# The gate z_s of all heads computed in the gate stage of the front instead of once a head in attention

## The chip, the core and the metric

The kernel runs on one core of a Trainium2 chip. Time is device microseconds of one execution. Five engines matter: TensorE (PE; its weight loads are the row PEld), VectorE (DVE), ScalarE (ACT), GpSimd (POOL), and SyncE (SP), which issues every transfer. The kernel is written engine by engine: each engine runs its instructions in the order in which the program has them, and waits on counters (semaphores) that other engines raise.

## The reference, cut to what matters

One layer of a hybrid encoder on 1,040 prompt rows (16 of them learned "meta" rows) and 8 x 16 sample rows, D = 1024, 8 heads of 128. All of it is float32.

```python
p = rmsnorm(x) @ w_in + b_in          # ten parts of 1024 columns
b, c, h, z_c, q, k, v, z_s, g_c, g_s = split(p)
y_c = silu(z_c) * (b * causal_conv3(c * h))
# per head: q, k normed; z = q.k / sqrt(d); beta = sigmoid(z)
# A[t,s] = beta[t,s] * prod_{s<j<t} (1 - beta[t,j]),  s < t
y_s = silu(z_s) * (A @ v)             # sample rows also see 512 cached k, v
m   = sigmoid(g_c) * (y_c @ w_conv_o) + sigmoid(g_s) * (y_s @ w_sb_o)
x   = x + m @ w_o
```

## The kernel before, in words

Every float32 product with a weight is made of three reduced-precision products (`split_product`, L64 to 73: high by high, low by high, high by low). A weight tile of 128 columns is therefore loaded raw, rounded on ACT (`split_hi`, L148) and its rest taken on POOL (`split_lo`, L153). One product of a tile with a chunk of 384 rows is 8 x 3 = 24 matmuls; the 1,152 live rows are three chunks (`CHL`).

The program has these stages, in this order:

- **Norm and convolution branch** (`front`, L174 on): x normed, turned and split into `x_hi`, `x_lo`; then 8 blocks of four weight tiles (C, h, B, z_c).
- **Gate stage of the front** (`two_blocks` on each engine: SP L298, PE L438, ACT L526, DVE L651): 8 blocks of three weight tiles, g_c, then w_conv_o, then g_s, on three PSUM banks (`g_banks`). ACT takes the sigmoids into `gate_c` and `gates_out`, DVE multiplies g_c with the product of w_conv_o. Both results of a block go to DRAM.
- **Attention** (L748 on): one pass per head, two heads per round of a loop, the last two heads written out after it. A head has slots. Slot 0 makes the scores of the first unit of 128 query rows (`scores`, L1027), turns two blocks of cached keys (`turn_cache`, L1049) and scores them (`cache_scores`, L1056). Slots 1 to 9 make the scores of the next unit, turn and weigh the unit before, and project q, k, v of one 128-row tile of the *next* head (`project`, L988). The last of the ten tiles is the 16 meta rows; the one before it holds the sample rows. Each projected tile is normed (DVE, ACT, POOL, DVE) and then turned on PE (`turn_rows`, L1003).
- **Merge and output** (L1419 on): products with w_sb_o and w_o.

For each unit ACT takes the sigmoids (`betas`, L1196), DVE runs a running product (scan, L1343) and a multiplication (L1347), and only then can PE turn the unit (`turn_a`, L1063).

In attention the gate z_s of a head is three further products with its own weight ring `wz` (`silu_gate`, L1015), in the projection's two banks. Chunk 0 stands at the end of the head before, chunks 1 and 2 in slot 0 (in the last head chunk 2 stands in slot 3). ACT's sigmoid is L1241, DVE's product with z_s L1363. At the end of the head DVE multiplies the head's output with it (L1385).

At the start of a head ACT first does the sigmoids, then copies the two turned key blocks (L1215), then rounds the next head's q, k, v weights in four pieces (L848). POOL takes the rests of the four pieces (L950). The next head's first projection tile takes the pieces one by one (L997 and 998): after each piece come six matmuls.

Of the kernel before, what the change touches and what calls it, by code (L numbers as in the profile page):

```python
# [31 lines left out]
P = 128  # L32
# [141 lines left out]
def front(c, d):  # L174
# [7 lines left out]
    with ExitStack() as ctx:  # L182
# [3 lines left out]
        wg = w.continued(KC, 6)  # L186
# [55 lines left out]
    m_stored, s_stored = c.sem("m1_stored"), c.sem("gate_s_stored")  # L242
# [16 lines left out]
    def gate_tile(j, i):  # L259

        b = i + j // 3
        if j % 3 == 1:
            return co_cols[:, :, bass.ds(b, 1), :]
        return w_cols[:, :, bass.ds(b + OFF["g_s" if j % 3 else "g_c"] // P, 1), :]

    def sync(sp, load_qkv, first_loads):
# [25 lines left out]
        sp.sem_inc(s_stored, 16)  # L292

        def load_gate(i, j):
            i, j = (i, j) if j < 6 else (i + 1, j - 6)
            wg.load(sp, i, j, gate_tile(j, 2 * i))

        def two_blocks(i, more):  # L298
            for b in range(2):
                if b == 0 or more:  # L300
                    load_gate(i, 3 * b + 3)
                    load_gate(i, 3 * b + 4)
                n = 2 * i + b
                if b and not more:
# [4 lines left out]
                if b == 0 or more:  # L309
                    load_gate(i, 3 * b + 5)  # L310
                else:
                    first_loads(sp)
                sp.wait_ge(s_ok, 3 * n + 3 + 3)
# [12 lines left out]
        sp.wait_ge(s_stored, 16 * (KC + 1))  # L326

    def gpsimd(pool):
# [39 lines left out]
        with pool.Fori(0, KC // 2) as i:  # L368
            for j in range(6):
                wg.split_lo(pool, i, j)  # L370

    def tensor(pe):
# [65 lines left out]
        def two_blocks(i, first):  # L438
            for j in range(6):
                b = 2 * i + j // 3  # L440
                wg.ready(pe, i, j)
                for n, (c0, c1) in enumerate(CHL):
                    if j % 3 == 0:
# [3 lines left out]
                    elif j % 3 == 1:  # L447
# [5 lines left out]
                    right = x_moving(c, c0, c1) if j % 3 != 1 else (  # L453
# [7 lines left out]
    def scalar(act, first_splits):  # L461
# [64 lines left out]
        def two_blocks(i, more):  # L526
            for b in range(2):
                m = 2 * i + b

                def split(j):  # L530
                    if b == 0 or more or j < 3:
                        jj = 3 * b + j
                        wg.split_hi(act, *((i, jj) if jj < 6 else (i + 1, jj - 6)))

                for n, (c0, c1) in enumerate(CHL):
                    hold(act, g_full, 9 * m + n + 1)
# [20 lines left out]
    def vector(dve):  # L557
# [1188 lines left out]
```

## Time and profile before

| | us |
|---|---|
| median of 3 runs (lowest, highest) | 1837.32 (1829.45, 1838.24) |
| span of the profiled execution | 1838.3 |
| PE busy | 1802.0 (98%) |
| PEld busy | 1696.6 (92%) |
| DVE, ACT, POOL busy | 562.2, 518.2, 364.3 |

The profile is of one execution. Its span runs from the first to the last instruction and is as long as the slowest of the timed runs, so nothing worth counting lies around it. Matmuls are pipelined: a matmul's row lasts longer than the distance to the next one, and the distance is what counts. The granted clock of TensorE is given as a share of full speed: 1.00 is 2.4 GHz and 0.50 is 1.2 GHz; values between are means over a stretch with both.

Three neighbouring stretches matter: the gate stage ends at about 746 us, attention's first head starts its scores at 799.44 us, and the later heads start theirs at about 904.9, 1009.8, 1116.9, 1224.7, 1331.9, 1437.5 and 1543.3 us. The merge follows at about 1621 us.

### The profile page before, as it was taken

The page shows a single profiled execution, that of the slowest core. Times are in us where ns is not written, and L with a number is a line of the kernel's source. Part 1 is how long each engine was busy: PE and PEld are TensorE (multiplying, and loading weights), DVE is VectorE, ACT ScalarE, POOL GpSimd, SP SyncE. Part 2 cuts the span into 40 slices and gives each one's busy share as a digit, 9 for nine tenths or more (in the row PEclk, how much of TensorE's full clock was granted, in tenths as well). Part 3 has the DMA queues.
Part 4 walks back from the last instruction along what each step waited for, and adds up shares of the span by engine and source line. Part 5 has one row for each costly group of instructions (what it writes and reads, how often), then busy time and mean ns, then how long its engine had stood idle before and what let it go on. Part 6 is the DMA issues. An engine that isn't in the chain of part 4 may idle for free.

```text
span 1838.3 us, 28271 instructions
## 1 busy us (share of the span) xinstructions
PE 1802.0 (98%) x10445; PEld 1696.6 (92%) x10445; DVE 562.2 (31%) x912; ACT 518.2 (28%) x1265; POOL 364.3 (20%) x324
## 2 busy tenths in 40 slices
PE   8999999999999999999999999999999999899998
PEld 7999999998999999888988898888989888799998
DVE  5333333323000000133342434324243433454311
ACT  6221212221111111243342434324243433422111
POOL 3121212211121221330211203021121200331211
PEclk9999999999999999999999999989999999889999
DMA  4111111111222212422232323213232122434344
GB/s 154 46 46 34 34 46 46 45 35 36 72 83 68 79 63 83 129 74 68 64 97 75 96 61 101 61 58 96 74 100 61 49 61 68 136 126 146 86 111 126
DMA packets 227898, 142.23 MB, mean 77 GB/s; under 512 B 8150, under 2 KB 220710, under 8 KB 227804
## 3 DMA queue, kind: packets, MB, share of 16 engines
q1 hardware_dynamic: 227804, 140.94, 25.9%
q8 instruction: 64, 1.05, 0.3%
q14 instruction: 30, 0.25, 0.0%
HBM read 112.98 MB, written 27.93 MB: 77 GB/s over the span
## 4 chain that ended last, share of the span: by engine, by line
PE 96%; DMA 1%; issue 1%; ACT 1%; SPq 1%; DVE 0%; POOL 0%; DVEq 0%; ACTq 0%; POOLq 0%
PE bank_p L70 21%; PE bank_p L71 20%; PE bank_p L72 20%; PE bank_o L1088 6%; PE bank_z L1040 4%; PE bank_t L1101 3%; PE bank_s L1060 3%; PE bank_o L71 3%; PE bank_o L70 3%; PE bank_o L72 3%; PE bank_t L1077 2%; PE bank_t L1053 2%; PE bank_z L71 1%; PE bank_z L70 1%; PE bank_z L72 1%
## 5 line engine op out<-in xcount | busy, mean ns | idle before, releaser
L70 PE MATMUL bank_p<-x_hi,w_hi 128*128 128x384 f32 (+1 forms) x1024 | 349.9, 342 | 5.0 <-ACTq L551 4.3
L71 PE MATMUL bank_p<-x_lo,w_hi 128*128 128x384 f32 (+1 forms) x1024 | 347.6, 339 | 0.0
L72 PE MATMUL bank_p<-x_hi,w_lo 128*128 128x384 f32 (+1 forms) x1024 | 347.4, 339 | 0.0
L153 POOL TENSOR_TENSOR w_lo<-w_raw,w_hi 128x1024 fp32r<-128x1024 f32 x56 | 139.5, 2490 | 557.0 <-ACT w_hi L148 557.0
L70 PE MATMUL bank_p<-wqkv_hi,x_hi 128*128 128x384 f32 (+1 forms) x640 | 226.3, 354 | 4.0 <-DVE v_rows L1326 4.0
L71 PE MATMUL bank_p<-wqkv_lo,x_hi 128*128 128x384 f32 (+1 forms) x640 | 217.7, 340 | 0.0
L72 PE MATMUL bank_p<-wqkv_hi,x_lo 128*128 128x384 f32 (+1 forms) x640 | 217.7, 340 | 0.0
L70 PEld LDWEIGHTS bank_p<-x_hi,w_hi 128*128 128x128 f32 x1024 | 193.2, 189 | 7.2 <-POOL w_lo L153 4.6
L72 PEld LDWEIGHTS bank_p<-x_hi,w_lo 128*128 128x128 f32 x1024 | 193.1, 189 | 0.0
L71 PEld LDWEIGHTS bank_p<-x_lo,w_hi 128*128 128x128 f32 x1024 | 193.1, 189 | 0.0
L1343 DVE TENSOR_TENSOR_SCAN one_minus_beta<-one_minus_beta 128x1040 f32<-128x1040 f32 (+8 forms) x72 | 108.0, 1500 | 66.9 <-ACT one_minus_beta L1192 66.3
L942 POOL TENSOR_SCALAR qk_meansq<-qk_sumsq 128x2 f32<-128x2 f32 x80 | 15.2, 191 | 568.7 <-ACT squares L1173 568.6
L70 PEld LDWEIGHTS bank_p<-wqkv_hi,x_hi 128*128 128x128 f32 (+1 forms) x640 | 120.2, 188 | 5.5 <-DVE v_rows L1326 4.4
L71 PEld LDWEIGHTS bank_p<-wqkv_lo,x_hi 128*128 128x128 f32 (+1 forms) x640 | 120.2, 188 | 1.3
L72 PEld LDWEIGHTS bank_p<-wqkv_hi,x_lo 128*128 128x128 f32 (+1 forms) x640 | 119.0, 186 | 1.3
L1088 PE MATMUL bank_o<-a_turned,v_rows 128*128 128x128 f32 (+1 forms) x704 | 118.3, 300 | 1.8 <-ACT a_turned L1230 1.8
L1333 DVE SCALAR_TENSOR_TENSOR qk_rows<-qk_rows,qk_rstd,qk_gain 128x128 f32<-128x128 f32 (+1 forms) x152 | 62.0, 446 | 167.3 <-POOL qk_rstd L944 166.3
L1088 PEld LDWEIGHTS bank_o<-a_turned,v_rows 128*128 128x128 f32 (+1 forms) x704 | 93.8, 195 | 17.6 <-issue 6.9
L148 ACT ACTIVATE w_hi<-w_raw 128x1024 fp32r<-128x1024 f32 x56 | 59.0, 1053 | 166.2 <-PE bank_p L72 89.9
L1040 PE MATMUL bank_z<-qk_turned 128*128 128x512 f32 (+1 forms) x192 | 80.3, 530 | 4.6 <-issue 4.6
L656 DVE TENSOR_TENSOR gates_out<-bank_p,gate_c 128x384 f32<-128x384 f32 x16 | 8.9, 558 | 247.4 <-PE bank_p L72 247.4
L950 POOL TENSOR_TENSOR wqkv_lo<-wqkv_raw,wqkv_hi 128x768 fp32r<-128x768 f32 x32 | 63.7, 2024 | 66.6 <-ACT wqkv_hi L848 66.5
(204 smaller groups left out, 3146.3 us busy)
## 6 DMA issues: line engine op xcount, KB each, us to landing
w_raw<-in_w_in SPq DMA_DIRECT2D x48, 512.0 KB, 3.8
cache_k_rows<-in_cache_k SPq DMA_DIRECT2D x64, 256.0 KB, 3.0
cache_v_rows<-in_cache_v SPq DMA_DIRECT2D x64, 256.0 KB, 3.0
wqkv_raw<-in_w_in SPq DMA_DIRECT2D x24, 512.0 KB, 5.3
m_part_scratch<-gates_out SPq DMA_DIRECT2D x8, 576.0 KB, 2.8
gate_scratch<-gates_out SPq DMA_DIRECT2D x8, 576.0 KB, 2.8
gate_s<-gate_scratch SPq DMA_DIRECT2D x8, 576.0 KB, 3.9
m_part<-m_part_scratch SPq DMA_DIRECT2D x8, 576.0 KB, 4.9
```

Source lines behind the costliest of these rows:

```text
L70: pe.matmul(out, lh(k), rh(k), start=k == 0, stop=False)
L71: pe.matmul(out, lh(k), rl(k), start=False, stop=False)
L72: mm = pe.matmul(out, ll(k), rh(k), start=False, stop=k == KC - 1)
L148: act.activation(self.hi[:, s, :, :], self.raw[:, s, :, :], ACT.Copy).then_inc(self.hi_ok, 1)
L153: pool.tensor_tensor(self.lo[:, s, :, :], self.raw[:, s, :, :], self.hi[:, s, :, :].bitcast(F32), ALU.subtract).then_inc(self.lo_ok, 1)
L950: pool.tensor_tensor(w3l[:, k, :], w3[:, k, :], w3h[:, k, :].bitcast(F32), ALU.subtract).then_inc(w3_lo, 1)
L1040: pe.matmul(c.bank_z[:, a:e], q, qk[:, par, 1, skip + a:skip + e], start=True, stop=e < w)
L1060: pe.matmul(c.bank_s[:, 0:PAST], qbd[:, b * P:(b + 1) * P], kt[:, b % 2, :], start=b == 0, stop=b == NB - 1).then_inc(kq_ok, 1)
L1088: mm = pe.matmul(c.bank_o[:, 0:P], v[0:n, par, t, :], at[0:n, gg % 2, m * P:(m + 1) * P], start=g == 0 and m == 0, stop=g == len(groups) - ...
L1101: mm = pe.matmul(bank[:, 0:DS], vc[:, b % 2, n, :], ats[:, n * P + b * DS:n * P + (b + 1) * DS], start=False, stop=n == PAST // P - 1)
L1333: mm = dve.scalar_tensor_tensor(out=qkn[0:n, s, j * P:(j + 1) * P], in0=qkn[0:n, s, j * P:(j + 1) * P], scalar=rs[0:n, s, j:j + 1], in1=ga ...
L1343: dve.tensor_tensor_scan(young_first, young_first, young_first, 1.0, ALU.mult, ALU.bypass).then_inc(scan_ok, 1)
```

## The change

A block of the gate stage gets a fourth weight tile, z_s, between w_conv_o and g_s. ACT takes its sigmoid into the `gate_c` tile, which g_c no longer needs by then, DVE multiplies it with z_s plus bias, and SP stores the result of each of the 8 blocks in DRAM. A block of z_s is one head's 128 columns. In attention SP loads one head's result into `zs` after the head before has used it. The products, sigmoids and multiplications of z_s leave attention, with the `wz` ring (its load, its split on ACT, its rest on POOL). A block of the same size stays reserved in SBUF. The two banks of the projection keep alternating; only their numbering changes.

```diff
@@ gate stage, SP
+                sp.wait_ge(z_ok, 3 * n + 3)
+                sp.dma_start(d["zsilu"][bass.ds(n, 1)].rearrange("o p n -> (o p) n"), gate[:, :]).then_inc(z_stored, 16)
@@ gate stage, PE
-            for j in range(6):
-                b = 2 * i + j // 3
+            for j in range(8):
+                b = 2 * i + j // 4
...
+                    elif j % 4 == 2:
+                        pe.wait_ge(m_ok, 3 * b + n + 1)
                     else:
-                        pe.wait_ge(m_ok, 3 * b + n + 1)
+                        pe.wait_ge(z_ok, 3 * b + n + 1)
@@ gate stage, ACT
+                act.wait_ge(z_stored, 16 * m + 16)
                 for n, (c0, c1) in enumerate(CHL):
-                    hold(act, g_full, 9 * m + n + 1)
+                    hold(act, g_full, 12 * m + n + 1)
...
+                for n, (c0, c1) in enumerate(CHL):
+                    hold(act, g_full, 12 * m + 6 + n + 1)
+                    act.activation(gate[:, c0 - META:c1 - META], g_banks[n][:, 0:c1 - c0], ACT.Sigmoid,
+                                   bias=bias("z_s", m)).then_inc(zsig_ok, 1)
@@ gate stage, DVE
+            for n, (c0, c1) in enumerate(CHL):
+                z = gate[:, c0 - META:c1 - META]
+                dve.wait_ge(zsig_ok, 3 * i + n + 1)
+                dve.scalar_tensor_tensor(out=z, in0=g_banks[n][:, 0:c1 - c0], scalar=bias("z_s", i), in1=z,
+                                         op0=ALU.add, op1=ALU.mult).then_inc(z_ok, 1)
@@ attention, SP
-                if slot == 1 and nxt2:
-                    sp.wait_ge(wz.lo_ok, h + 2 + 1)
-                    load_z(sp, h + 2)
...
                 sp.dma_start(d["ys"][bass.ds(h, 1)].rearrange("o p n -> (o p) n"), ot[:, :]).then_inc(y_stored, 16)
+                load_z(h + 1)
@@ attention, POOL
                 rstd(h + 1, 0)
-                wz.split_lo(pool, h + 1, 0)
@@ attention, PE
             turn_cache(h, plan, 0)
             turn_cache(h, plan, 1)
-            silu_gate(h, 1, z_bank(h, par, 1))
             cache_scores(h, plan, 0)
             cache_scores(h, plan, 1)
-            if nxt:
-                silu_gate(h, 2, z_bank(h, par, 2))
...
-                elif slot == LATE_Z:
-                    silu_gate(h, 2, z_bank(h, par, 2))
...
                 turn_rows(h + 1, TILES - 2, turn_bank(h, plan, ("x", TILES - 2)))
-                silu_gate(h + 1, 0, proj_bank(h, par, 2 + TILES),
-                          lambda: turn_rows(h + 1, TILES - 1, turn_bank(h, plan, ("x", TILES - 1))))
+                turn_rows(h + 1, TILES - 1, turn_bank(h, plan, ("x", TILES - 1)))
@@ attention, DVE
             sticks(h, par, 0)
-            for n in (1, 2) if nxt else (1,):
-                z_silu(h, n, z_bank(h, par, n))
...
+            dve.wait_ge(z_in, 16 * h + 16)
             for a, e in [(0, LIVE)] if nxt else LIVE_CHUNKS:
                 dve.tensor_tensor(ot[:, a:e], zs[:, a:e], ot[:, a:e], ALU.mult).then_inc(y_ok, 1)
```

Where the instructions stand shows best on PE around the boundary of two heads. In the kernel before, from the turning of the sample tile (L1012, L1013, 128 columns) to the scores of the next head's first unit (L1040), with the meta tile's turning (L1013, 16 columns) inside the first z_s product; of the 18 and 6 matmuls of that product the first three and the last three are shown:

```order
L1013 MATMUL bank_t<-ident,qk_rows 128x128
L70 MATMUL bank_p<-x_hi,wz_hi 128x384
L71 MATMUL bank_p<-x_lo,wz_hi 128x384
L72 MATMUL bank_p<-x_hi,wz_lo 128x384
...
L1013 MATMUL bank_t<-ident,qk_rows 128x16
...
L70 MATMUL bank_p<-x_hi,wz_hi 128x384
L71 MATMUL bank_p<-x_lo,wz_hi 128x384
L72 MATMUL bank_p<-x_hi,wz_lo 128x384
L818 UNCONDITIONAL_BRANCH
...
L1040 MATMUL bank_z<-qk_turned 128x512 x2
```

The same place on PE in the changed kernel, on to the cached keys' scores (L1056), the second unit's scores (L1036, 512 and 400 columns) and the first projection of the next head:

```order
L1021 MATMUL bank_t<-ident,qk_rows 128x128
L1021 MATMUL bank_t<-ident,qk_rows 128x16
L833 UNCONDITIONAL_BRANCH
...
L1036 MATMUL bank_z<-qk_turned 128x512 x2
...
L1049 MATMUL bank_t<-ident,cache_k_rows 128x128 x4
...
L1056 MATMUL bank_s<-cache_k_turned,q_block_diagonal 128x512
...
L1036 MATMUL bank_z<-qk_turned 128x400
...
L70 MATMUL bank_p<-wqkv_hi,x_hi 128x384
```

Nothing of PE's stands any longer between the two turnings, between the turned keys and their scores, or between those and the second unit's scores: 72 matmuls a head have left these three places.

On DVE, from the start of a head to its first projected rows (before, then changed); the rows with SCALAR_TENSOR_TENSOR on `one_minus_beta` are the scans:

```order
L1343 SCALAR_TENSOR_TENSOR one_minus_beta<-one_minus_beta 128x1040
L1346 REGISTER_ALU
L1347 TENSOR_TENSOR beta<-beta,one_minus_beta 128x1039
L1362 ISA
L1363 ISA
L1363 SCALAR_TENSOR_TENSOR silu_z<-bank_p,bias_turned,silu_z 128x384
L1362 REGISTER_ALU
L1363 SCALAR_TENSOR_TENSOR silu_z<-bank_p,bias_turned,silu_z 128x384
L1343 SCALAR_TENSOR_TENSOR one_minus_beta<-one_minus_beta 128x912
```

```order
L1314 SCALAR_TENSOR_TENSOR one_minus_beta<-one_minus_beta 128x1040
L1317 REGISTER_ALU
L1318 TENSOR_TENSOR beta<-beta,one_minus_beta 128x1039
L1314 SCALAR_TENSOR_TENSOR one_minus_beta<-one_minus_beta 128x912
L1317 REGISTER_ALU
L1318 TENSOR_TENSOR beta<-beta,one_minus_beta 128x911
```

The second unit's scan now follows the first unit's multiplication directly.

## Rows read from the trace of the kernel before

**Rows 1.** Part 1 of the page: busy time of the engines over the span.

```profile
PE 1802.0 (98%) x10445; PEld 1696.6 (92%) x10445; DVE 562.2 (31%) x912; ACT 518.2 (28%) x1265; POOL 364.3 (20%) x324
```

**Rows 2.** Part 4 of the page: the chain that ended last, by engine.

```profile
PE 96%; DMA 1%; issue 1%; ACT 1%; SPq 1%; DVE 0%; POOL 0%; DVEq 0%; ACTq 0%; POOLq 0%
```

**Rows 3.** Busy time by stretch: us; PE, PEld, DVE, ACT, POOL; clock, DMA, GB/s.

```profile
450.00:745.00 295.00, 295.00 (x1693) 295.00 (x1692) 13.38 (x24) 51.43 (x72) 61.28 (x28) 1.00 0.23 74
905.00:1010.00 105.00, 102.41 (x637) 90.65 (x636) 39.43 (x70) 38.88 (x121) 19.35 (x26) 1.00 0.29 80
```

**Rows 4.** Timeline, PE, end of head 0, start of head 1: start, duration.

```profile
900.26 0.27 PE L1013 MATMUL bank_t<-ident,qk_rows 128*128 128x128 f32 x1
...
903.60 0.23 PE L1013 MATMUL bank_t<-ident,qk_rows 16*128 16x16 f32 x1
...
904.91 1.88 PE L1040 MATMUL bank_z<-qk_turned 128*128 128x512 f32 x4
...
924.64 0.60 PE L1053 MATMUL bank_t<-ident,cache_k_rows 128*128 128x128 f32 x4
```

**Rows 5.** Timeline of the meta tile there: DVE's norm, ACT's copy.

```profile
902.53 0.35 DVE L1333 SCALAR_TENSOR_TENSOR qk_rows<-qk_rows,qk_rstd,qk_gain 16x128 f32<-16x128 f32 x1 [1.27 <-POOL qk_rstd L944]
...
903.86 0.18 ACT L1183 ACTIVATE qk_turned<-bank_t 128x16 f32<-128x16 f32 x1 [2.37 <-PE bank_t L1013]
```

**Rows 6.** Timeline, ACT, start of head 1.

```profile
907.07 0.18 ACT L1192 ACTIVATE one_minus_beta<-bank_t 128x16 f32<-128x16 f32 x1 [1.19 <-PE bank_t L1046]
...
909.02 1.12 ACT L1215 ACTIVATE cache_k_turned<-bank_t 128x512 f32<-128x512 f32 x2
909.97 3.08 ACT L848 ACTIVATE wqkv_hi<-wqkv_raw 128x768 fp32r<-128x768 f32 x4
```

**Rows 7.** POOL's rests there, and all of L950 (ns: min/median/max).

```profile
910.95 8.08 POOL L950 TENSOR_TENSOR wqkv_lo<-wqkv_raw,wqkv_hi 128x768 fp32r<-128x768 f32 x4 [8.21 <-ACT wqkv_hi L848]
...
L950 POOL TENSOR_TENSOR wqkv_lo<-wqkv_raw,wqkv_hi x32: 1817/1842/2703, 734.7 to 1449.8; 128x768 fp32r<-128x768 f32 x32
```

**Rows 8.** Timeline, DVE, start of head 1.

```profile
910.72 1.24 DVE L1347 TENSOR_TENSOR beta<-beta,one_minus_beta 128x1039 f32<-128x1039 f32 x1
...
920.75 2.06 DVE L1343 TENSOR_TENSOR_SCAN one_minus_beta<-one_minus_beta 128x912 f32<-128x912 f32 x1 [1.22 <-ACT one_minus_beta L1192]
```

**Rows 9.** Last head: POOL, then DVE, then that scan's form over all heads.

```profile
1594.66 2.64 POOL L970 TENSOR_TENSOR x_lo<-wqkv_raw,x_hi 128x1152 fp32r<-128x1152 f32 x1 [4.26 <-ACT x_hi L1246]
...
1595.51 2.64 DVE L1343 TENSOR_TENSOR_SCAN one_minus_beta<-one_minus_beta 128x400 f32<-128x400 f32 x1 [3.25 <-ACT one_minus_beta L1192]
...
L1343 DVE TENSOR_TENSOR_SCAN one_minus_beta<-one_minus_beta 128x400 f32<-128x400 f32 x8 | 9.5, 1190 | 3.2 <-ACT one_minus_beta L1192 3.2
```

**Rows 10.** The loop's edge, head 1 to 2: DVE, PE, PE, POOL.

```profile
1004.82 0.48 DVE L1333 SCALAR_TENSOR_TENSOR qk_rows<-qk_rows,qk_rstd,qk_gain 16x128 f32<-16x128 f32 x1 [1.27 <-POOL qk_rstd L944]
...
1005.89 0.23 PE L1013 MATMUL bank_t<-ident,qk_rows 16*128 16x16 f32 x1
...
1009.76 3.50 PE L1040 MATMUL bank_z<-qk_turned 128*128 128x512 f32 x4 [2.38 <-issue]
...
1017.58 2.70 POOL L950 TENSOR_TENSOR wqkv_lo<-wqkv_raw,wqkv_hi 128x768 fp32r<-128x768 f32 x1 [12.42 <-ACT wqkv_hi L848]
```

**Rows 11.** Busy time by stretch, after that edge.

```profile
1010.00:1011.00 1.00, 1.00 (x2) 0.39 (x2) 0.00 (x0) 0.00 (x0) 0.00 (x0) 0.54 0.09 25
...
1013.00:1014.00 1.00, 1.00 (x8) 0.86 (x6) 0.00 (x0) 0.29 (x3) 0.00 (x0) 0.76 0.00 0
```

**Rows 12.** The last head: ACT, PE, PE, and a stretch of it.

```profile
1547.47 1.12 ACT L1215 ACTIVATE cache_k_turned<-bank_t 128x512 f32<-128x512 f32 x2
...
1550.57 1.88 PE L1060 MATMUL bank_s<-cache_k_turned,q_block_diagonal 128*128 128x512 f32 x4
...
1556.47 0.63 PE L1053 MATMUL bank_t<-ident,cache_k_rows 128*128 128x128 f32 x4 [1.56 <-ACT a_turned L1230]
...
1553.00:1563.00 10.00, 8.44 (x49) 5.80 (x48) 3.46 (x3) 4.20 (x8) 0.00 (x0) 1.00 0.18 52
```

More of the change, by code:

```diff
@@ L259, in gate_tile @@
     def gate_tile(j, i):
-        b = i + j // 3
-        if j % 3 == 1:
+        b = i + j // 4
+        if j % 4 == 1:
             return co_cols[:, :, bass.ds(b, 1), :]
-        return w_cols[:, :, bass.ds(b + OFF["g_s" if j % 3 else "g_c"] // P, 1), :]
+        return w_cols[:, :, bass.ds(b + OFF[("g_c", None, "z_s", "g_s")[j % 4]] // P, 1), :]
     def sync(sp, load_qkv, first_loads):
@@ L299, in two_blocks @@
             for b in range(2):
-                if b == 0 or more:
-                    load_gate(i, 3 * b + 3)
-                    load_gate(i, 3 * b + 4)
+                ahead = b == 0 or more
+                load_gate(i, 4 * b + 3)
+                if ahead:
+                    load_gate(i, 4 * b + 4)
                 n = 2 * i + b
-                if b and not more:
+                if not ahead:
                     sp.wait_ge(yl_ok, 3 * KC)
@@ L438, in two_blocks @@
         def two_blocks(i, first):
-            for j in range(6):
-                b = 2 * i + j // 3
+            for j in range(8):
+                b = 2 * i + j // 4
                 wg.ready(pe, i, j)
                 for n, (c0, c1) in enumerate(CHL):
-                    if j % 3 == 0:
+                    if j % 4 == 0:
                         if first and j == 0:
@@ L1013, in turn_rows @@
             pe.transpose(bank[:, P:P + n], qkn[0:n, t % 2, P:2 * P], c.ident[0:n, 0:n]).then_inc(t_full, 1)
-        def silu_gate(h, n, number, between=None):
-            c0, c1 = CHL[n]
-            num, bank = number
-            if n == 0:
-                wz.ready(pe, h, 0)
-            pe.wait_ge(proj_out, num + 1)
-            wz.product(pe, 0, bank[:, 0:c1 - c0], x_moving(c, c0, c1), range(KC - 2))
-            if between:
-                between()
-            wz.product(pe, 0, bank[:, 0:c1 - c0], x_moving(c, c0, c1), range(KC - 2, KC)).then_inc(proj_ok, 1)
         def scores(h, par, u, plan):
@@ L1235, in copy_o @@
             act.activation(ot[:, SEQ + b * DS:SEQ + (b + 1) * DS], bank[:, 0:DS], ACT.Copy).then_inc(t_out, 1)
-        def z_sigmoid(h, n, number):
-            c0, c1 = CHL[n]
-            num, bank = number
-            hold(act, proj_ok, num + 1)
-            act.activation(zs[:, c0 - META:c1 - META], bank[:, 0:c1 - c0], ACT.Sigmoid,
-                           bias=c.bias[:, head_block("z_s", h)]).then_inc(zsig_ok, 1)
         def split_y_hi(k, src):
@@ L1274, in head @@
                     turned(step)
-                if slot == LATE_Z and not nxt:
-                    z_sigmoid(h, 2, z_bank(h, par, 2))
                 if slot == UNITS - 3 and not nxt:
@@ L1283, in head @@
                     squares(h + 1, slot - 1)
-                if slot == 1 and nxt:
-                    wz.split_hi(act, h + 1, 0)
                 for k in [] if nxt else Y_AGAIN.get(slot, []):
@@ L1357, in take_o @@
             dve.tensor_copy(ot[:, a:a + P], c.bank_o[:, 0:P]).then_inc(o_out, 1)
-        def z_silu(h, n, number):
-            c0, c1 = CHL[n]
-            z = zs[:, c0 - META:c1 - META]
-            dve.wait_ge(zsig_ok, 3 * h + n + 1)
-            dve.scalar_tensor_tensor(out=z, in0=number[1][:, 0:c1 - c0],
-                                     scalar=c.bias[:, head_block("z_s", h)], in1=z,
-                                     op0=ALU.add, op1=ALU.mult).then_inc(proj_out, 1)
         def head(h, par, pairs, nxt, nxt2):
@@ L1374, in head @@
                     sticks(h, par, slot)
-                if slot == LATE_Z and not nxt:
-                    z_silu(h, 2, z_bank(h, par, 2))
                 if nxt:
-                    rows(h + 1, 1 - par, pairs + par, slot - 1, proj_bank(h, par, 2 + slot - 1))
+                    rows(h + 1, 1 - par, pairs + par, slot - 1, proj_bank(h, par, slot - 1))
                 take_o(h, slot - 1)
```

81 lines of the change are left out of this document (35 added, 46 removed).

## Prediction, on record before the changed kernel was run

> **What bounds the kernel now.** Read first part 1 of the page: PE is busy for 98% of the span [rows 1]. Then the chain of waits: 96% of it is PE, so what PE spends in order is nearly the whole time [rows 2]. The third view is the busy time by stretch, because the change takes work out of one stage and puts it into another. In the gate stage of the front PE has no gap, and DVE, ACT and POOL are busy for 5, 17 and 21% of it; in a head of attention they are busy for 38, 37 and 18% [rows 3]. From a busy share it looks as if PE bound both stages alike. The fourth view, the timeline of one boundary between two heads, says otherwise. There PE is kept busy by the z_s products, while the other engines run three chains that are as long as those products: the norm of the meta tile, the copies of the turned keys, and POOL's rests of the next q, k, v weights [rows 4 to 7]. The question of this change is how far attention shrinks when that cover is gone.
>
> **What the front pays.** The change adds 8 weight tiles x 3 chunks x 24 = 576 matmuls to the gate stage. 1693 matmuls took 295.00 us there, 0.174 us each [rows 3], so it pays 576 x 0.174 = 100.4 us. ACT's sigmoid, DVE's product, the split and the store of z_s lie beside that: PE comes back to a bank after the two other banks' products, 8.4 us later, and the engines have over three quarters of the stage idle. If that cover failed for all 24 chunks, one sigmoid and one product of about 0.6 us each a chunk would add some 29 us; with 8.4 us of slack I take nothing. The new waits on ACT and SP concern stores that have a whole weight tile (12.5 us) to land.
>
> **What attention gives back: the start of a head.** After the sample tile's turning at 900.26 PE now has only the meta tile's turning, which waits for DVE's norm. That norm ends at 902.53 + 0.35 = 902.88, and its chain (DVE, ACT, POOL, DVE) holds no z_s work [rows 5]. Before, from the turning to the end of ACT's copy took 903.60 to 904.04, 0.44 us [rows 4, 5]. So the scores can start at 902.88 + 0.44 and some 0.2 of handing over, 903.55, not 904.91: 1.36 us earlier, where the product removed was worth 24 x 0.174 = 4.2. I count this for six of the eight starts (the first head's, and five between heads). At the two edges of the loop PE first has its branch: 3.87 us lie between the meta tile's turning and the scores [rows 10]. The norm there ends at 1005.30, 0.59 before the turning, and six matmuls (1.05) leave the queue behind it, so the gain is 0.54 to 1.6; I take 1.1. Together 6 x 1.36 + 2 x 1.1 = 10.4.
>
> **Slot 0.** Count from the start of the scores, T. Before, the first projection of the next head ends at 924.64 - 904.91 = T + 19.73 [rows 4]. Now, at full clock: ACT's sigmoids start at T + 2.16, its key copies run to T + 5.2, its four rounded weight pieces from T + 5.06 to T + 8.14 [rows 6]. POOL's first piece starts at T + 6.04 and takes 2.70, since DVE's multiplication runs at that moment; the others take 1.84 [rows 7, 8]. PE waits for the first key copy (T + 4.7), scores two key blocks and the second unit, and turns the first unit, done at about T + 9. The second unit's scan was at T + 15.8, after POOL's last piece [rows 8]. Without the two products it is ready at about T + 9.4, in the middle of POOL's second piece. What happens then is seen in the last head: a scan of 400 began at 1595.51 under a POOL operation that ran to 1597.30, and took 2.64 us, where the mean of its form is 1.19 [rows 9]. The waiting engine comes next, and the other then waits for it, as POOL's 2.70 shows. So: piece 2 ends at T + 10.6, scan (2.06) to T + 12.65, piece 3 to T + 14.5, multiplication (1.24 x 911 / 1039 = 1.1) to T + 15.6, piece 4 to T + 17.45. Six matmuls (1.05) follow it: T + 18.55. Slot 0 gains 1.18, where two products, 8.4, were taken out. Seven heads: 8.3. Without that alternation POOL ends at T + 14.1 as before, the projection at T + 15.3, and the gain is 4.4 a head.
>
> Here a rule of the Trainium skill bears on the sum (SBUF — State Buffer, § Who interferes with whom): a DVE instruction with two SBUF inputs contends with a GpSimd instruction that reads SBUF. It names no scan. If it holds for scans, slot 0 gains 8.3 in all, if they are exempt 30.8. The rows show a scan being held, so the rule is taken to hold.
>
> **The clock.** The boundary now has PE nearly idle from 900.5 to 903.5. The only gap like it in the trace is the loop's edge, 2.38 us without a matmul [rows 10]; within the next us the clock was at its low level (1.2 GHz), and it was back three and a half us after it fell [rows 11]. The scores took 3.50 instead of 1.88, and POOL's first piece started at 1017.58 - 1009.76 = T + 7.82 instead of T + 6.04: 1.78 late. I take 1.0 of it (the fall may come after part of the scores) for five starts, and nothing for the two that pay it already. Later in slot 0 PE does six matmuls, waits for a piece, does six again: about 3 us of work in the 8.6 before T + 18.55. I expect the clock low there as well. The last six matmuls then take 0.9 more, and of some three us of low clock behind them I count 0.7: 1.6 for each of seven heads. Together 5 x 1.0 + 7 x 1.6 = 16.2 lost.
>
> The skill has a rule that would make it worse (TensorE: Matmul & The Clock Gate, § A second HAM failure mode: psum-queue depth-cycling): short idle times between groups of matmuls are enough to make the clock swing. The trace disagrees for gaps of 1.56 us: that stretch of the last head stayed at full clock [rows 12]. By the rule as it stands, the third rival would be the forecast.
>
> **The last head** has no projection. Its key scores waited for nothing but the product: the first key copy was done at 1548.0, they came at 1550.57, so 2.5 are gained [rows 12]. In slot 3 the product of 4.2 gives way to a wait like that of 1.56 in slot 1: 2.6. Less 0.9 for a slow start: 4.2.
>
> **Sum.** +100.4 - 10.4 - 8.3 + 16.2 - 4.2 = +93.7 us. Against the profiled span that is 1838.3 + 93.7 = 1932.0; the median of the runs shown is 1.0 below the span, so 1931.
>
> **Rivals.**
> *Little is lost to POOL or the clock.* The scan does not hold POOL and the clock stays up: attention gives back 10.4 + 7 x 4.4 + 5.1 = 46.3, net +54, 1891. For it: the low clock is seen behind only two edges and in the last head. Against it: the held scan [rows 9]. One of the two alone gives +70 to +78.
> *PE stays the bound and the work is only moved: not slower.* Every head shrinks by the full 12.5, because the other engines, idle for over 60% of a head, run ahead: 8 x 12.5 = 100 come back, 1838. It decides if the meta tile's norm is done before 900.5 and POOL's last piece before T + 9. Rows 5 and 7 show them at 902.88 and T + 14.1, and neither chain has a z_s step in it. That is the main evidence against it. A small gain could come on top only if the loop's edges lost their low clock.
> *The clock stays low through all of slot 0.* PE's work from T to the projection's end, 19.73 less two products of 4.2 = 11.3 us, then takes 22.6; with a gap of 1.6 before the key scores the end is T + 24.2, 4.5 later than before in each of seven heads. Net 100.4 - 10.4 + 31 - 4.2 = +117, 1955. For it: the waits between the pieces. Against it: the edges recovered within one stretch of work.
>
> **Chances.** The forecast, some 1912 to 1946: 0.60. The first rival, 1886 to 1912: 0.22. The third, 1946 and more: 0.13. Not slower: 0.05, of which 0.02 faster. Half a per cent, 9 us, is about what a measurement of this kernel can tell from no change. The range goes from 1898 to 1950: it leaves out about half of the first rival, half of the third and the whole of the second, some 2 in 10 together. The ends of the unknowns (the scan's hold, 4.4 or 1.18 a head; the clock, 0 or 16.2) lie inside it singly.
>
> **What would show it.** In the changed profile the gate stage should be 100 us longer with PE at full clock and no gap. Heads that lasted 105 to 107 us should last about as long as before, within 3 us, although each has 72 matmuls less. L950's four pieces should take 11 us a head instead of 8.08, with a scan of 912 that takes over 3 us beside them. PE should show a gap of 2.5 us before the meta tile's turning, one before the key scores, and two before the third and fourth part of the first projection, with the clock low near the end of them. The forecast is wrong in its main point if heads shrink to 100 us or less; if the pieces still take 8 us, the scan's term was wrong; if the clock stays at full level there, the clock's was.

## The result and the profile after

The changed kernel takes 1930.55 us (median of 4 runs, 1923.19 to 1941.3), the kernel before 1837.78 us (4 runs, 1829.45 to 1844.98); the ratio is 1.0517, with a 95% interval of 1.0466 to 1.0569. The change costs about 93 us. The profiled execution of the changed kernel took 1923.19 us, with a span of 1921.4; it is the shortest of its four, so its span lies only 83.1 above that of before.

Part 1 of the page after and the first line of its chain of waits (part 4), against [rows 1, 2]:

```profile
PE 1827.5 (95%) x10445; PEld 1706.7 (89%) x10445; DVE 564.7 (29%) x912; ACT 519.3 (27%) x1265; POOL 381.0 (20%) x324
...
PE 86%; issue 5%; POOL 4%; ACT 1%; DVE 1%; DMA 1%; SPq 1%; POOLq 0%; DVEq 0%; ACTq 0%
```

The count of matmuls is the same, 10445, but the chain is no longer PE's alone: POOL and "issue" have 9% of it, where they had 1%. The busy time by stretch says in which stage. First the gate stage after, then the seven heads from the first scores of head 0 to those of head 7 (columns as in [rows 3]):

```profile
450.00:850.00 400.00, 400.00 (x2293) 400.00 (x2292) 28.21 (x48) 74.11 (x106) 80.47 (x36) 1.00 0.23 77
...
898.54:1629.07 730.53, 670.42 (x3941) 571.97 (x3942) 260.50 (x462) 250.84 (x812) 135.06 (x175) 0.94 0.27 78
```

and the same seven heads before:

```profile
799.44:1543.31 743.87, 737.72 (x4447) 654.34 (x4447) 271.04 (x483) 268.70 (x840) 135.16 (x182) 0.97 0.27 76
```

The gate stage has no gap and full clock, and still 0.174 us a matmul (400.00 / 2293): it is longer by its matmuls. In the heads 504 matmuls are gone (7 x 72), worth 504 x 0.174 = 87.7 us, but the stretch is shorter by 13.3 only. The two rows show where the rest went. PE's time without a matmul rose from 743.87 - 737.72 = 6.2 to 730.53 - 670.42 = 60.1, by 54.0. And PE's busy time fell to 670.4 instead of 737.7 - 87.7 = 650.0: 20.4 us more than the work that is left should take, mainly because it ran more often at the low clock (0.94 for 0.97). 54.0 + 20.4 - 87.7 = -13.3.

What PE waited for in the changed kernel (us in total, times, longest):

```profile
PE bank_t L1021 <- DVE qk_rows L1304: 20.0, 8, 2.7
PE bank_p L70 <- POOL wqkv_lo L961: 19.4, 16, 2.2
PE bank_s L1056 <- ACT cache_k_turned L1205: 11.0, 8, 1.7
PE bank_z L1036 <- issue: 9.5, 2, 4.8
```

These are the meta tile's norm, POOL's pieces of the next weights, the turned keys' copies, and the two edges of the loop. The sums are of the whole kernel; in the seven heads alone they are 18.2, 19.4, 9.7 and 9.5, together 56.8 of the 60.1. The boundary between heads 2 and 3 shows them in place, against [rows 4, 7, 8] (timeline of PE, then of POOL, then of DVE):

```profile
1209.27 0.27 PE L1021 MATMUL bank_t<-ident,qk_rows 128*128 128x128 f32 x1
1212.13 0.20 PE L1021 MATMUL bank_t<-ident,qk_rows 16*128 16x16 f32 x1 [2.58 <-DVE qk_rows L1304]
1212.68 2.81 PE L1036 MATMUL bank_z<-qk_turned 128*128 128x512 f32 x4 [0.35 <-ACT qk_turned L1173]
...
1218.62 1.98 PE L1056 MATMUL bank_s<-cache_k_turned,q_block_diagonal 128*128 128x512 f32 x4 [1.13 <-ACT cache_k_turned L1205]
...
1227.92 0.69 PE L70 MATMUL bank_p<-wqkv_hi,x_hi 128*128 128x384 f32 x1 [2.20 <-POOL wqkv_lo L961]
...
1232.64 1.05 PE L1049 MATMUL bank_t<-ident,cache_k_rows 128*128 128x128 f32 x4
...
1219.86 10.64 POOL L961 TENSOR_TENSOR wqkv_lo<-wqkv_raw,wqkv_hi 128x768 fp32r<-128x768 f32 x4 [8.12 <-ACT wqkv_hi L859]
...
1223.19 3.08 DVE L1314 TENSOR_TENSOR_SCAN one_minus_beta<-one_minus_beta 128x912 f32<-128x912 f32 x1 [2.31 <-ACT one_minus_beta L1182]
1226.39 2.43 DVE L1318 TENSOR_TENSOR beta<-beta,one_minus_beta 128x911 f32<-128x911 f32 x1
```

The reader is to see two things. Scan and pieces hold each other: four pieces take 10.64 us for 8.08, the scan 3.08 for 2.06, its product 2.43. And the first projection ends at 1232.64 - 1212.68 = T + 19.96, although 48 matmuls less stand ahead of it; before it ended at T + 19.73.

### The profile page after: what moved, and what is told of

It is laid out like the page before. It is cut to its first block, busy times and chain, and to the rows that moved or that the text cites. A ratio compares the mean times of both kernels' runs of the same rounds, so it can differ in the third digit from the quotient of the medians.

```text
span 1921.4 us, 28276 instructions
## 1 busy us (share of the span) xinstructions
PE 1827.5 (95%) x10445; PEld 1706.7 (89%) x10445; DVE 564.7 (29%) x912; ACT 519.3 (27%) x1265; POOL 381.0 (20%) x324
## 4 chain that ended last, share of the span: by engine, by line
PE 86%; issue 5%; POOL 4%; ACT 1%; DVE 1%; DMA 1%; SPq 1%; POOLq 0%; DVEq 0%; ACTq 0%
PE bank_p L70 19%; PE bank_p L71 18%; PE bank_p L72 18%; PE bank_o L1084 5%; PE bank_t L1097 3%; PE bank_o L71 3%; PE bank_o L70 3%; PE bank_o L72 3%; POOL wqkv_lo L961 3%; PE bank_z L1036 2%; PE bank_s L1056 2%; PE bank_t L1073 2%; PE bank_t L1049 1%; PE bank_z L71 1%; PE bank_z L72 1%
## 5 line engine op out<-in xcount | busy, mean ns | idle before, releaser
L70 PE MATMUL bank_p<-x_hi,w_hi 128*128 128x384 f32 (+1 forms) x1152 | 393.8, 342 | 5.0 <-ACTq L567 4.3
L72 PE MATMUL bank_p<-x_hi,w_lo 128*128 128x384 f32 (+1 forms) x1152 | 391.3, 340 | 0.0
L71 PE MATMUL bank_p<-x_lo,w_hi 128*128 128x384 f32 (+1 forms) x1152 | 391.3, 340 | 0.0
L153 POOL TENSOR_TENSOR w_lo<-w_raw,w_hi 128x1024 fp32r<-128x1024 f32 x64 | 158.7, 2480 | 638.8 <-ACT w_hi L148 638.8
L70 PE MATMUL bank_p<-wqkv_hi,x_hi 128*128 128x384 f32 (+1 forms) x640 | 226.8, 354 | 22.2 <-POOL wqkv_lo L961 19.4
L70 PEld LDWEIGHTS bank_p<-x_hi,w_hi 128*128 128x128 f32 x1152 | 217.7, 189 | 7.2 <-POOL w_lo L153 4.6
L72 PEld LDWEIGHTS bank_p<-x_hi,w_lo 128*128 128x128 f32 x1152 | 217.5, 189 | 0.0
L71 PEld LDWEIGHTS bank_p<-x_lo,w_hi 128*128 128x128 f32 x1152 | 217.4, 189 | 0.0
L148 ACT ACTIVATE w_hi<-w_raw 128x1024 fp32r<-128x1024 f32 x64 | 67.4, 1053 | 176.8 <-PE bank_p L72 89.9
L1036 PE MATMUL bank_z<-qk_turned 128*128 128x512 f32 (+1 forms) x192 | 88.7, 576 | 11.6 <-issue 9.5
L1304 DVE SCALAR_TENSOR_TENSOR qk_rows<-qk_rows,qk_rstd,qk_gain 128x128 f32<-128x128 f32 (+1 forms) x152 | 47.3, 350 | 163.7 <-POOL qk_rstd L955 162.7
L961 POOL TENSOR_TENSOR wqkv_lo<-wqkv_raw,wqkv_hi 128x768 fp32r<-128x768 f32 x32 | 80.0, 2530 | 69.0 <-ACT wqkv_hi L859 68.9
```

What stands on the lines that cost most here:

```text
L70: pe.matmul(out, lh(k), rh(k), start=k == 0, stop=False)
L71: pe.matmul(out, lh(k), rl(k), start=False, stop=False)
L72: mm = pe.matmul(out, ll(k), rh(k), start=False, stop=k == KC - 1)
L148: act.activation(self.hi[:, s, :, :], self.raw[:, s, :, :], ACT.Copy).then_inc(self.hi_ok, 1)
L153: pool.tensor_tensor(self.lo[:, s, :, :], self.raw[:, s, :, :], self.hi[:, s, :, :].bitcast(F32), ALU.subtract).then_inc(self.lo_ok, 1)
L961: pool.tensor_tensor(w3l[:, k, :], w3[:, k, :], w3h[:, k, :].bitcast(F32), ALU.subtract).then_inc(w3_lo, 1)
```

## The experiments

**The front's price: e1_front_cut and e11_front_of_before.**

```
-    wg.product(pe, j, g_banks[n][:, 0:c1 - c0], right)
+    if j % 4 == 2: two matmuls (k = 0: hi, lo) instead of 24
```

> The changed kernel with the front's product for z_s cut from 24 matmuls a chunk to 2; z_s is therefore not what the reference asks for, and all else (its loads, splits, sigmoid, store and load) stays. It leaves 528 matmuls out of the front, 528 x 0.174 = 91.9 us of TensorE. Theory A (the front pays its matmuls in full, and attention gave back only about 7 to 17 us of the 100 that it lost): 1930.5 - 92 = 1839 us, level with the kernel before, although TensorE does 528 matmuls less than there. Rival B (part of the 93 us is not the front's matmuls but z's extra transfers, splits and waits, in the front or in the heads): clearly above 1845, by as much as that part is. Under A the heads of attention keep their starts relative to each other within 1 us.

Measured 1871.5 us (ratio to before 1.0136, 1.0074 to 1.0198): neither. The front became shorter by 58.8 (first scores at 839.8 for 898.5), not 91.9. A new wait took the place of the matmuls, seven times in the stage, 15.5 us in all. One of them in the timeline of PE, the busy time of the stretch behind it, with PE's clock at 0.57, and that of the stretch behind another one (601.46):

```profile
642.99 0.45 PE L70 MATMUL bank_p<-x_hi,w_hi 128*128 128x384 f32 x1 [2.22 <-POOL w_lo L153]
```

```profile
644.00:648.00 4.00, 4.00 (x16) 4.00 (x15) 0.00 (x0) 0.00 (x0) 1.31 (x1) 0.57 0.86 284
...
602.00:606.00 4.00, 4.00 (x25) 4.00 (x24) 0.00 (x0) 0.00 (x0) 1.79 (x1) 1.00 0.74 228
```

Without z_s's matmuls the weights' split comes too late. The clock is low behind this wait and two others of the seven; behind the other four, as long, it stays up. So the run does not price the front, and a second one was made that takes the whole stage out.

```
-def front(...)  # of the changed kernel, 8 weight tiles a pair of blocks
+def front(...)  # of the kernel before, 6
-    sp.dma_start(zs, d["zsilu"][head])
+    sp.dma_start(zs, d["sgate"][head])
```

> The front of the kernel before with the attention of the changed one: nothing of z_s is computed, and each head loads the stored gate of the m part in its place, so that its y is not what the reference asks for. It is the price of the front by itself, which the run with a shortened product did not give since there weight splits took over as the bound. Theory A (the front pays its 576 matmuls and nothing else): first scores at 799 us as in the kernel before, heads as in the changed kernel, 1930 - 100 = 1830 us, in 1822 to 1838: no faster than the kernel before by more than 1%, though it leaves out 576 matmuls, two splits, a sigmoid and a product for each of eight heads. Rival B (TensorE is bound, attention gives back what it lost): 1738 us.

Measured 1833.6 us; ratio to before 0.9989, 0.9956 to 1.0021. Theory A. This is the shortest statement of the case: attention without its 576 z_s matmuls takes as long as with them, so whatever pays them elsewhere is lost in full.

**Cover put back: e2_products_all, e3_products_slot0, e4_products_end.** The same product, with x as both factors, at the old places, into a bank that is free there; nothing else of z_s comes back.

```
+ again(1, range(KC), bank_p[1])        # after turn_cache(1)            e2, e3
+ if nxt: again(2, range(KC), bank_p[1]) # after cache_scores(1)          e2, e3
+ wait proj_out                         # the bank is free               e2, e4
+ again(0, range(KC - 2), bank_p[0])    # ahead of the meta turning      e2, e4
+ again(0, range(KC - 2, KC), bank_p[0]) # behind it                      e2, e4
```

> The changed kernel with 24 further matmuls of the old size at each of the three places in a head where the products of z_s stood before (two in the first slot, one around the turning of the meta tile); their result is read by nobody. 528 matmuls, 91.9 us of TensorE at full clock. Theory A (those places are waits: meta norm chain, key copies, GpSimd's pieces; the products were cover): heads as long as in the kernel before, which were 13 us longer over seven heads than in the changed one, so 1930.5 + 13 = 1943 us, in 1935 to 1952; GpSimd's four pieces back to 8.1 us a head and the low clock behind the gaps gone. Rival B (TensorE is bound and its time simply moves with its matmuls): 1930.5 + 92 = 2022 us.

> The changed kernel with the 24 further unread matmuls only at the two places in a head's first slot (behind the turning of the first two key caches, and behind their scores): 15 groups, 360 matmuls, 62.6 us of TensorE. Theory A (GpSimd's pieces and the key copies end that slot, so the matmuls fill waits of 1.1 us for the copies and of some 2.5 us for pieces, and let the scan and the pieces run apart): the first projection of a head ends at T + 19.7 to 20.5, where it ends at 19.8 on average now; 1930 us, in 1926 to 1942. Rival B (TensorE is bound there): 1993 us.

> The changed kernel with the 24 further unread matmuls only at a head's end, 18 ahead of the meta tile's turning and 6 behind it, as the z_s product lay before: 7 groups, 168 matmuls, 29.2 us of TensorE. Theory A (a wait of 2.6 us for the meta tile's norm and one of 0.35 us for its copy stand there, and low clock behind them stretches the first scores from 1.88 to about 3 us): the 4.2 us cover 2.9 us of waiting and give back about 1 us of clock, so a head is within 0.5 us of as long as now; at the loop's three edges the wait of 4.8 us before the first scores goes back to about 2.4 us; 1930 us, in 1926 to 1940. Rival B (TensorE is bound there): 1960 us.

Measured: e2 1931.7 us (ratio to before 1.0508, 1.0462 to 1.0553), e3 1935.0 (1.0508, 1.0465 to 1.0551), e4 1920.9 (1.0429, 1.0391 to 1.0467). Against 1930.5 the added 528, 360 and 168 matmuls, 92, 63 and 29 us of TensorE, move the time by +1, +5 and -10 us. Rival B is out by 90, 58 and 39. e2's seven heads by stretch, then its POOL at the boundary between heads 2 and 3, against the changed kernel's rows above:

```profile
894.70:1626.80 732.10, 724.35 (x4445) 641.28 (x4446) 244.10 (x462) 250.03 (x812) 118.87 (x175) 0.99 0.28 79
```

```profile
1217.62 8.08 POOL L961 TENSOR_TENSOR wqkv_lo<-wqkv_raw,wqkv_hi 128x768 fp32r<-128x768 f32 x4 [8.21 <-ACT wqkv_hi L859]
```

PE's waiting is back at 7.8 us, the clock at 0.99, the pieces at 8.08: the products had been filling waits, holding the clock and, by delaying the second unit's scan, keeping it apart from POOL. Three expectations missed in part. e2 came out 11 us under its 1943, most likely because I had taken the heads' length from the one profile of the kernel before, whose clock is 0.97 in them, not 0.99. e3's time lies in its range, but its first projections end at T + 19.9 to 22.7, where T + 20.5 was the latest foretold. e4 came out 5 us under its range; its profile is of the slowest of its four executions (1928.3), which lies inside the range, so why the others were faster stays open. The waits at the loop's edges are 2.8 and 3.3 us in e4, not 2.4.

**Scan and pieces kept apart: e5_scan_waits.**

```
+ if slot == 1 and nxt:
+     dve.wait_ge(w3_lo, 4 * h + 8)
  sticks(h, par, slot)
```

> The changed kernel with one wait more: in each of the seven heads VectorE starts the scan of the second unit (912 wide) only when GpSimd's four pieces are done. Theory A (scan and pieces hold each other, and the pieces hold the first projection): pieces back from 10.65 to 8.1 us a head, the projection's end 2.5 us earlier, at about T + 17.3, while the scan that starts later is not missed (its turning comes behind the projection and a key turning); 7 x 2.5 = 17 us, 1930 - 17 = 1913 us, in 1905 to 1922. Rival B (the pieces are slow for their own reason, or TensorE sets the slot): pieces still above 10 us, 1930 us. Rival C (the scan becomes what TensorE waits for): above 1932 us.

Measured 1903.6 us (ratio to before 1.0391, 1.0331 to 1.0452), 27 less. The same boundary in the timeline (POOL, DVE), then the 12 us around the projection by stretch, in this kernel and in the changed one:

```profile
1210.47 8.06 POOL L961 TENSOR_TENSOR wqkv_lo<-wqkv_raw,wqkv_hi 128x768 fp32r<-128x768 f32 x4 [8.53 <-ACT wqkv_hi L859]
1218.57 2.06 DVE L1314 TENSOR_TENSOR_SCAN one_minus_beta<-one_minus_beta 128x912 f32<-128x912 f32 x1 [7.07 <-POOL wqkv_lo L961]
```

```profile
1215.00:1227.00 12.00, 11.06 (x62) 8.45 (x63) 4.60 (x7) 3.21 (x10) 4.42 (x4) 1.00 0.66 148
```

```profile
1224.00:1236.00 12.00, 9.16 (x40) 7.62 (x40) 5.33 (x4) 1.84 (x5) 6.50 (x3) 0.72 0.37 103
```

One wait more makes the kernel faster: the pieces are back at 8.06, the projection ends at T + 16.4 to 17.4, and PE's waits for single pieces fall from 2.2 to 0.5 us at most, behind which the clock stays up (1.00 for 0.72 here; it is low around the projection in five of the seven heads of the changed kernel and in none of e5's). The expectation counted the 17 us of the pieces alone; the other 10 are most likely that clock.

**The pieces earlier: e6_hi_early, and in the kernel before e7_hi_early_before.**

```
+ if nxt: split_qkv_hi(act, h + 1)
  betas(h, par, 0, plan); turned(("k", 0)); turned(("k", 1))
- if nxt: split_qkv_hi(act, h + 1)
```

> The changed kernel with ScalarE's four copies of the next head's weights (0.77 us each) ahead of the head's first sigmoids, in the 3.4 us in which ScalarE stands idle there, so that GpSimd's four pieces start some 6.5 us earlier, at about T + 0.8. Theory A (the first projection waits for the pieces, and the low clock follows those waits): pieces done by T + 10.5, beside the scan of 1040 in place of that of 912; that scan a good us later, the first turning of weights with it; projection ended at T + 14.5 to 15.5 in place of 19.8; 7 x 4.7 = 33 us, and some 8 us of low clock in the slot: 1890 us, in 1880 to 1900. Rival B (TensorE or the key copies set the slot): within 5 us of 1930.

> The same move of ScalarE's four copies in the kernel before, as a control. Theory A (there the products of z_s covered the pieces, so their time is not on the path): 1838 us, in 1832 to 1844, though the pieces run as much earlier as in the changed kernel. Rival B (an earlier split shortens any kernel's heads, covered or not): some 30 us less, about 1805.

Measured: e6 1900.0 us (ratio to before 1.0373, 1.0314 to 1.0432), 30 less, at the edge of its range; e7 1840.9 (1.0033, 0.9996 to 1.0069), no change. The same edit is worth 30 us without the products and nothing with them. It is not quite the same edit in its effect, though: in e7 the first sigmoids come 1.6 us later, behind the copies, the pieces start at T + 1.8 and not at T + 0.7, and PE gets a wait that the kernel before does not have:

```profile
PE bank_t L1053 <- ACT beta L1192: 9.7, 7, 1.6
```

So these 10 us may hide a small gain from the earlier pieces, but not one of 30. In e6 the hold moves to the first scan: 3.32 us on average in the seven heads for the 1040 wide one, for 2.32; the projection ends at T + 15.6 to 16.6, a good half us later than foretold.

**Keys early as well: e8_hi_and_keys_early.**

```
  turn_rows(h + 1, sample)
+ turn_cache(h + 1, 0); turn_cache(h + 1, 1)   # from behind scores(h + 1, 0)
  turn_rows(h + 1, meta)
```

> As the last but one, and the first two key caches of a head are turned by TensorE (1.7 us) and copied by ScalarE (1.1 us) at the end of the head before, ahead of the meta tile's turning, where TensorE waits 2.6 us. Theory A (three waits took the place of the products, each with its own remedy): the wait of 2.6 us falls under 1.2 us, that of 1.1 us for key copies goes, and the first slot is bound by scores, sigmoid, scan and product (about 7.3 us) and then the projection: its end at T + 12.5 to 13; 7 x 7 = 49 us, and 10 us of clock: 1870 us, in 1858 to 1885. Rival B (once the pieces are early the rest of the slot does not matter): as the run with early copies alone, 1890 us.

Measured 1899.3 us (1.0355, 1.0293 to 1.0417): Rival B's number, but not its reason. Two waits went as theory A says (the norm's from 20.0 to 10.7 us in all, the key copies' gone), and a new one took their place. What PE waited for, then the timeline of DVE and PE at one boundary, T = 1199.92:

```profile
PE bank_t L1074 <- DVE beta L1327: 22.6, 8, 3.5
PE bank_t L1022 <- DVE qk_rows L1313: 10.7, 8, 1.6
```

```profile
1204.89 3.24 DVE L1323 TENSOR_TENSOR_SCAN one_minus_beta<-one_minus_beta 128x1040 f32<-128x1040 f32 x1 [5.77 <-ACT one_minus_beta L1188]
1208.26 2.58 DVE L1327 TENSOR_TENSOR beta<-beta,one_minus_beta 128x1039 f32<-128x1039 f32 x1
...
1210.89 1.87 PE L1074 MATMUL bank_t<-ident,beta 128*16 128x128 f32 x8 [3.21 <-DVE beta L1327]
```

Scan and product of the first unit, 2.32 and 1.24 us in the changed kernel, take 3.24 and 2.58 under the pieces, and now PE stands there. The next run takes POOL out.

**The subtractions on VectorE: e9_lo_on_vector.**

```
- pool: split_qkv_lo(h + 1)
+ dve:  for j in range(4): wait w3_hi; w3l = w3 - w3h   # ahead of sticks(h, par, 0)
```

> The run with early copies and early key caches once more, with the four subtractions of the weights' low parts moved from GpSimd to VectorE, ahead of the head's first scan, where VectorE stands idle for 5.8 us. Theory A (in that run the first turning waited 3.2 us because scan (3.24 us for 2.32) and product (2.58 for 1.24) were held by GpSimd's pieces): scan at 2.3 us, product at 1.24 us, the wait for the product under 1 us in place of 3.2 us, projection ended at T + 14.5 to 15.5 in place of 17.7; 7 x 3 = 21 us less than 1899: 1878 us, in 1866 to 1888. Rival B (VectorE's time itself is what that slot lacks: four pieces of about 0.9 us stand ahead of the scan and delay it by as much as GpSimd did): 1895 us or more.

Measured 1876.9 us (1.0243, 1.0179 to 1.0307). The boundary, T = 1191.27 (DVE, then PE):

```profile
1191.92 3.57 DVE L1344 TENSOR_TENSOR wqkv_lo<-wqkv_raw,wqkv_hi 128x768 fp32r<-128x768 f32 x4 [1.44 <-ACT wqkv_hi L860]
1196.40 2.33 DVE L1322 TENSOR_TENSOR_SCAN one_minus_beta<-one_minus_beta 128x1040 f32<-128x1040 f32 x1 [0.91 <-ACT one_minus_beta L1187]
1198.85 1.24 DVE L1326 TENSOR_TENSOR beta<-beta,one_minus_beta 128x1039 f32<-128x1039 f32 x1
...
1200.14 1.04 PE L1073 MATMUL bank_t<-ident,beta 128*16 128x128 f32 x8 [0.95 <-DVE beta L1326]
...
1205.21 0.60 PE L1049 MATMUL bank_t<-ident,cache_k_rows 128*128 128x128 f32 x4
```

Theory A: scan and product at their own 2.33 and 1.24, the wait 0.95 for 3.21, the projection's end at T + 13.9. The scan waits 0.91 for ScalarE and not for the pieces. The pieces are also shorter on VectorE (0.95 us each for 1.83), so the run does not say how much of the 22 us is the hold alone.

**The loop's edge, and all together: e10_unrolled, e12_all_unrolled.**

```
- with eng.Fori(0, HEADS // 2 - 1) as i:
+ for i in range(HEADS // 2 - 1):
```

> The changed kernel with the loop over three pairs of heads written out, so that no engine jumps back at a pair's end. Theory A (the two waits of 4.8 us before the first scores of heads 2 and 4 are TensorE's wait for its next instructions after the jump): they fall to the 0.35 us of the other boundaries, 2 x 4.4 = 9 us, and some low clock behind them: 1920 us, in 1910 to 1927. Rival B (those waits are for data and only not named in the records): still 4.8 us, 1930 us.

> The changed kernel with every remedy: early copies, early key caches, subtractions on VectorE, and the loop written out. Theory A: the run with the subtractions on VectorE less 9 us for the loop's edges, 1869 us, in 1855 to 1880; what is left over the kernel before is the rest of the wait for the meta tile's norm with the low clock behind it. Rival B (the waits at the loop's edges only change their name): as that run, 1878.

Measured: e10 1918.2 us (1.0446, 1.0391 to 1.0501); e12 1859.6 (1.0149, 1.0090 to 1.0207). The boundary that was the second edge, in the changed kernel and in e10 (timeline of PE):

```profile
1315.98 0.20 PE L1021 MATMUL bank_t<-ident,qk_rows 16*128 16x16 f32 x1 [2.69 <-DVE qk_rows L1304]
...
1320.98 2.07 PE L1036 MATMUL bank_z<-qk_turned 128*128 128x512 f32 x2 [4.80 <-issue]
```

```profile
1306.61 0.23 PE L1021 MATMUL bank_t<-ident,qk_rows 16*128 16x16 f32 x1 [2.41 <-DVE qk_rows L1304]
1307.12 2.93 PE L1036 MATMUL bank_z<-qk_turned 128*128 128x512 f32 x3 [0.27 <-ACT qk_turned L1173]
```

The wait at the edge was the jump's. e12 is the best version with z_s in the front, 71 us under the changed kernel; it is still 1.5% slower than the kernel before, so no version with z_s in the front beats it. What the remedies together would do to the kernel before was not run; e7 tried one of them there.

## Why the prediction came out right, step by step

The forecast was 1931 us in 1898 to 1950; 1930.55 was measured. The terms, by the profiles:

- **What the front pays: right.** +100.4 less the first head's earlier start makes +99.0; the first scores came at 898.54 for 799.44, +99.1, and e11 gives 97 on the medians (1930.5 - 1833.6). That the first agrees to 0.1 is luck: in the profiles of kernels with the changed front the first scores come between 894.7 and 899.5 (e1 apart).
- **Start of a head: right at plain boundaries, wrong at the loop's edges.** The norm's wait is 2.58 at the boundary shown, as foreseen (2.5), and from the sample tile's turning to the scores it takes 3.41 for 4.65, 1.24 less (1.36 foretold). At the edges I counted a gain of 1.1 each. There the scores come 5.00 after the meta tile's turning (1315.98 to 1320.98), for 3.87 before [rows 10]. The step that failed is that the norm's end sets them: TensorE's wait behind its jump grew from 2.38 to 4.80 as the six matmuls that stood in it went. From the norm's end to the scores it is 5.24 (1315.74 to 1320.98) for 4.46 (1005.30 to 1009.76), a loss of 0.8 in place of 1.1 gained, 3.8 us for both. The seven starts gained 4.9 and not 9.0.
- **Slot 0: right.** Pieces 10.65 us at five boundaries of seven and 9.8 at two (11 foretold), scan 3.08 (over 3), projection's end T + 18.65 to 20.92 with the clock's part (T + 18.55 at full clock, some 0.9 to 1.9 more). e5 shows that the hold is the cause. Its price, though, is larger than the term: 27 us for 22.5 (30.8 - 8.3), most likely since the clock falls in the waits that the hold makes.
- **The clock: right in kind, too small in size, and blind to one place.** 16.2 were foretold for boundary and projection. From 6 us ahead of T to 24 behind it the low level lasts 72 us in the seven heads, for 7 before. A matmul of 384 columns then comes every 0.32 us (1228.40 and 1228.72 in the changed kernel) and not every 0.174, so some 23 us were lost there (an estimate: 46% of PE's busy time at the low level). The later part of the heads, of which no term speaks, has low clock too, without any gap: 20 us, for 41 in the profile of before (twice the share missing from 1.00, times the stretch, summed over seven), some 9 us won. The last of these stretches, before and after:

```profile
1461.51:1537.31 75.80, 75.45 (x466) 68.18 (x466) 26.60 (x54) 25.26 (x94) 10.26 (x19) 0.95 0.21 60
```

```profile
1551.11:1623.07 71.96, 71.61 (x457) 64.25 (x456) 24.56 (x53) 24.80 (x94) 7.05 (x16) 1.00 0.22 63
```

  The prediction's reading that the loop's edge is the only gap with low clock behind it overlooked two: PE waits 4.31 us ahead of 442.31 and 4.04 ahead of 767.63, and the clock is low behind both. The low clock came at the boundary in all seven heads and around the projection in five. At the boundary shown, in stretches of 4 us from T on (the seventh number is the clock), it is low at the scores, up at the second unit, low in the projection, and up again:

```profile
1212.68:1216.68 4.00, 4.00 (x12) 2.31 (x12) 0.00 (x0) 0.69 (x3) 0.00 (x0) 0.63 0.37 138
...
1220.68:1224.68 4.00, 3.71 (x20) 2.58 (x19) 1.69 (x2) 3.74 (x7) 4.00 (x3) 1.00 0.00 0
...
1228.68:1232.68 4.00, 3.65 (x12) 3.04 (x12) 0.15 (x1) 0.00 (x0) 1.82 (x1) 0.50 0.18 53
...
1236.68:1240.68 4.00, 4.00 (x20) 2.36 (x19) 0.91 (x3) 1.84 (x6) 0.89 (x2) 1.00 0.69 155
```

- **The last head: right.** From first scores to its last weighing 73.4 us (1629.07 to 1702.48) for 76.6 (1543.31 to 1619.87): 3.2 for 4.2.
- **Net: right, and closer than the terms deserve.** Of the seven heads the terms foretold -9.0 at the starts, +3.0 from T to the projection's end and +4.9 behind it, -1.1 in all; the profiles show -4.9, -2.2 and -6.2, together -13.3. Some 9 us of the 13.3 is the low clock late in the heads. So on the profiled spans the change costs 83.1, 10.6 less than the sum, while on the medians it costs 92.8. That 1931 and 1930.55 lie so close is luck: the terms are off by 4 to 11 us, to both sides. Executions of one kernel differ by as much, and with their clock: the kernel before took 1826.65 us at a mean clock of 0.983 and 1847.42 at 0.970. The same attention took 730.5 us for seven heads in the changed kernel's profile, 731.8 in e11's and 739.7 in e1's.
- **The rivals.** The work merely moved (1838) falls with e11 and e2. Little lost to POOL and the clock (1891) falls with e5 and the clock's rows. The clock low through all of slot 0 (1955) is not what these rows show: it recovers between the two spells.

The Trainium skill's rule on the shared port (SBUF — State Buffer, § Who interferes with whom) was taken to hold for scans; the kernel gives its scan one SBUF tile as both inputs. The traces agree: scan, product and pieces ran long together in the changed kernel, e6 and e8, and at their own lengths in e5 and e9. The Trainium skill's rule on idle times between groups (TensorE: Matmul & The Clock Gate, § A second HAM failure mode: psum-queue depth-cycling) agrees with the waits of 2.2 to 2.7 us in the heads of the changed kernel, behind each of which the clock was low, but not with four of the seven waits of 2.2 us in e1's gate stage, nor with those of 0.5 us in e5.

Open: why e4 is faster than foretold, and what decides how much low clock there is late in the heads: 41 us in the profile of the kernel before, but 12 in e7's, whose matmuls are the same in the same order.

## What to carry over

Work that keeps a saturated engine busy may be what hides three other chains. Before it is moved out, follow those chains at the place itself, each to its own end, and count how much of the stage is left when it is gone; the busy shares of the other engines (40% and less [rows 3]) say nothing on that. When such a wait is then removed, expect the next: early pieces moved the hold to another scan, and only giving POOL's subtractions to VectorE (e9), and taking the jump off TensorE (e10), freed slot and edge.

## What the runs showed of the hardware

- Adding a wait made a kernel 27 us faster: it kept a VectorE scan from running under GpSimd's subtraction (e5). The same subtraction of 128x768 takes 0.95 us on VectorE (e9) and 1.83 on GpSimd (e5).
- The clock also falls without any gap. In the kernel before, TensorE is busy throughout these stretches and between them; the clock is at its low level (1.2 GHz) in the second. Between them it did matmuls of 16 columns (8 of them in 1.04 us, twice), but it did the same from 1400.3 on, in the first stretch, and the clock stayed up behind those. So what brought it down is not shown:

```profile
1400.00:1408.00 8.00, 8.00 (x59) 7.68 (x58) 2.24 (x7) 2.41 (x11) 0.88 (x2) 1.00 0.24 68
...
1414.00:1416.00 2.00, 2.00 (x8) 2.00 (x8) 0.61 (x3) 1.06 (x6) 0.88 (x2) 0.50 0.45 131
```

- TensorE's wait behind a loop's jump was 2.20 and 2.38 us with six matmuls ahead of it, 4.71 and 4.80 with none, 2.6 to 3.3 in e2 and e4 with the six put back, and gone (0.27) with the loop written out in e10: what is queued there hides part of it.
